# Shift and scale of the first modulation: from VectorE multiply-adds to TensorE column products

### What is the reference?

```python
c_act = jax.nn.silu(c)                                  # (1, 1024)
mod = (c_act @ w_ada[l] + b_ada[l])[:, None, :]         # (1, 1, 6144)
shift1, scale1, gate1, shift2, scale2, gate2 = jnp.split(mod, 6, axis=-1)
h = modulate(rmsnorm(x, norm1_w[l]), shift1, scale1)    # h * (1 + scale) + shift
proj = h @ w_in[l]                                      # the wide input projection
...
```

### What was edited?

- Groups 0 and 1 take no `condition` steps. `turn` multiplies each 128x128 square of a w_ada piece by a column of `c_act` on TensorE and accumulates in `ps_mod`: four pieces x four slices x eight column products. Groups 2 to 4 are as before.
- The four pieces have four places: the two buffers of before, and `spare`, which lies where h will be.
- The order on TensorE is pieces 0 and 1, the sum of squares, pieces 2 and 3, `product(0, 1)`.
- The order of loads is piece 0, x, weight blocks 0 and 1, pieces 1, 2 and 3, the mask, pieces 4 and 5. In the loop, pieces 6 to 9 are issued behind weight blocks 2 to 5 (before: pieces 4 to 9 behind blocks 2 to 7).
- The low parts of weight blocks 0 and 1, x times 1/rms and all low parts of h are made on VectorE; the copies of the core's own positions on ScalarE.

```diff
@@ block.sync
         def load_piece(n):
-            if n >= 2:
-                sp.wait_ge(acc_free, n - 1)
+            if n >= 6:
+                sp.wait_ge(acc_free, n - 5)
+            else:
+                sp.wait_ge(turned, PIECE * (n - 3))
             sp.dma_start(wa[:, n % 2], d["w_ada"][n // 2, n % 2]).then_inc(ld_a[n % 2], 16)
...
-        load_piece(0)
+        sp.dma_start(wa[:, 0], d["w_ada"][0, 0]).then_inc(ld_first[0], 16)
         for k in range(KD):
             sp.dma_start(xT(k), d["xT"][k]).then_inc(ld_x[k], 16)
-        for n in (1, 2):
-            load_piece(n)
         for s in range(2):
             sp.dma_start(raw[:, s], d["w_in"][s]).then_inc(ld[s], 16)
-        sp.wait_ge(acc_free, 2)
+        sp.dma_start(wa[:, 1], d["w_ada"][0, 1]).then_inc(ld_first[1], 16)
+        sp.dma_start(spare[:, 0:PIECE], d["w_ada"][1, 0]).then_inc(ld_first[2], 16)
         for k in range(PIECE):
-            sp.dma_start(wa[:, 1, k], d["w_ada"][1, 1][:, k]).then_inc(ld_last[k], 16)
+            sp.dma_start(spare[:, PIECE + k], d["w_ada"][1, 1][:, k]).then_inc(ld_last[k], 16)
+        sp.wait_ge(sum_done, KD - 1)
+        sp.dma_start(mask, d["mask"]).then_inc(ld_mask, 16)
+        for n in (4, 5):
+            load_piece(n)
...
         for n in range(N):
             sp.wait_ge(lo_done, n + 1)
             sp.dma_start(raw[:, n % 2], d["w_in"][n + 2]).then_inc(ld[n % 2], 16)
-            if n < 6:
-                load_piece(4 + n)
...
+            if n < 4:
+                load_piece(6 + n)
@@ block.scalar
                 act.activation(g.h_hi[:, k - 1], hf[:, (k - 1) % 2], ACT.Copy).then_inc(hh_done, 1)
+                act.activation(g.h_own[:, k - 1], hf[:, (k - 1) % 2, T0:S], ACT.Copy).then_inc(own_done, 1)
@@ block.gpsimd
-        low(0)
-        low(1)
-        pool.wait_ge(rstd_done, 1)
-        for k in range(KD):
-            pool.tensor_tensor(xT(k), xT(k), rstd[:], ALU.mult).then_inc(xn_done, 1)
-        for k in range(1, KD, 2):
-            pool.wait_ge(hh_done, k + 1)
-            pool.tensor_tensor(g.h_lo[:, k], hf[:, 1], as_f32(g.h_hi[:, k]), ALU.subtract).then_inc(hl_pool, 1)
@@ block.vector
-        for k in range(PIECE):
-            condition(0, k)
...
-        for k in range(PIECE, KD):
-            if k == KD - 2:
-                dve.wait_ge(std_done, 1)
-                dve.reciprocal(rstd[:], rstd[:]).then_inc(rstd_done, 1)
-            condition(0, k)
-        for k in range(KD):
-            condition(1, k)
+        for n in range(2):
+            low(n)
+        dve.wait_ge(std_done, 1)
+        dve.reciprocal(rstd[:], rstd[:]).then_inc(rstd_done, 1)
+        dve.wait_ge(rstd_done, 1)
+        for k in range(KD):
+            dve.tensor_tensor(xT(k), xT(k), rstd[:], ALU.mult).then_inc(xn_done, 1)
         dve.wait_ge(ld_small, 16 * 4)
-        dve.wait_ge(mod_done, 2)
+        dve.wait_ge(turned, 4 * PIECE)
...
-        for k in range(0, KD, 2):
-            masked(k)
-            masked(k + 1)
-            dve.wait_ge(hh_done, k + 1)
-            dve.tensor_tensor(g.h_lo[:, k], hf[:, 0], as_f32(g.h_hi[:, k]), ALU.subtract).then_inc(hl_dve, 1)
+        for k in range(KD + 1):
+            if k < KD:
+                masked(k)
+            if k:
+                remainder(k - 1)
@@ block.tensor
+        def turn(n, part, slices, landed):
+
+            pe.wait_ge(landed, 16)
+            for k in slices:
+                grp, row = n // 2, n % 2 * PIECE + k
+                for m in range(KD):
+                    mm = pe.matmul(ps_mod[:, grp * KD + m:grp * KD + m + 1], part[:, k, m * P:(m + 1) * P], g.c_act[:, row:row + 1],
+                                   start=n == 0 and k == 0 and m == 0, stop=n == 3 and row == KD - 1 and m == KD - 1,
+                                   skip_group_check=True)
+                mm.then_inc(turned, 1)
+
+        pe.wait_ge(c_done, 1)
+        turn(0, wa[:, 0], range(PIECE), ld_first[0])
+        turn(1, wa[:, 1], range(PIECE), ld_first[1])
         pe.wait_ge(ld_ones, 16)
         pe.wait_ge(sum_done, KD - 1)
...
         mm.then_inc(ss_done, 1)
-        columns(0)
-        columns(1)
+        turn(2, spare[:, 0:PIECE], range(PIECE), ld_first[2])
+        for k in range(PIECE):
+            turn(3, spare[:, PIECE:KD], (k,), ld_last[k])
         product(0, 1)
```

More of the change, by code:

```diff
@@ L110, in project_a @@
     wa, acc = ph.sb("wa", [P, 2, PIECE, D]), ph.sb("acc", [P, 2, D])
+    spare = g.spare
     sq, rstd = ph.sb("sq", [P, 2, S]), ph.sb("rstd", [P, S])
@@ L120, in project_a @@
     ld_small, ld_c, ld_x, ld_a = ph.sem("ld_small"), ph.sem("ld_c"), ph.sems("ld_x", KD), ph.sems("ld_a", 2)
-    ld_ones, ld_const, ld_last, ld_mask = ph.sem("ld_ones"), ph.sem("ld_const"), ph.sems("ld_last", PIECE), ph.sem("ld_mask")
+    ld_ones, ld_const, ld_mask = ph.sem("ld_ones"), ph.sem("ld_const"), ph.sem("ld_mask")
+    ld_first, ld_last, turned = ph.sems("ld_first", 3), ph.sems("ld_last", PIECE), ph.sem("turned")
     st = ph.sems("st", 2)
@@ L125, in project_a @@
     mod_done, step, xn_done, xs_done = (ph.sem(n) for n in ("mod_done", "step", "xn_done", "xs_done"))
-    hf_done, own_done, hh_done, hl_dve, hl_pool = (ph.sem(n) for n in ("hf_done", "own_done", "hh_done", "hl_dve", "hl_pool"))
+    hf_done, own_done, hh_done, hl_done = (ph.sem(n) for n in ("hf_done", "own_done", "hh_done", "hl_done"))
     hi_done, lo_done, mm_done, out_done = (ph.sem(n) for n in ("hi_done", "lo_done", "mm_done", "out_done"))
@@ L218, in _ @@
         split(1)
-        act.dma_start(mask, d["mask"]).then_inc(ld_mask, 16)
         act.wait_ge(step, 2)
@@ L243, in low @@
             s = n % 2
+            if n == 2:
+                pool.wait_ge(lo_done, 2)
             pool.wait_ge(hi_done, n + 1)
@@ L268, in condition @@
             dst, c_k = acc[:, grp % 2], g.c_act[:, k:k + 1]
[L269 to L272, removed]
+            done = (grp - 2) * KD + k
+            if k % PIECE == 0:
+                dve.wait_ge(ld_a[n % 2], 16 * (grp - 1))
             if k == 0:
-                if grp >= 2:
-                    dve.wait_ge(mod_done, grp - 1)
+                if grp >= 4:
+                    dve.wait_ge(mod_done, grp - 3)
                 ins = dve.tensor_scalar(dst, wa[:, 0, 0], c_k, None, ALU.mult)
             else:
-                dve.wait_ge(acc_done, grp * KD + k)
+                dve.wait_ge(acc_done, done)
                 ins = dve.scalar_tensor_tensor(dst, wa[:, n % 2, k % PIECE], c_k, dst, ALU.mult, ALU.add)
@@ L281, in condition, with low @@
             if k % PIECE == PIECE - 1:
-                dve.wait_ge(acc_done, PIECE * n + PIECE)
+                dve.wait_ge(acc_done, done + 1)
                 dve.sem_inc(acc_free, 1)
+        def low(n):
+            dve.wait_ge(hi_done, n + 1)
+            dve.tensor_tensor(w_lo[:, n], raw[:, n, 0:KD * P].rearrange("p (k m) -> p k m", k=KD), as_f32(w_hi[:, n]), ALU.subtract)
+            dve.tensor_copy(taps[:, n], raw[:, n, KD * P:BLK]).then_inc(lo_done, 1)
         def convolve(n):
@@ L297, in masked, with remainder @@
             if k >= 2:
-                dve.wait_ge((hl_dve, hl_pool)[k % 2], k // 2)
+                dve.wait_ge(hl_done, k - 1)
                 dve.wait_ge(own_done, k - 1)
             dve.scalar_tensor_tensor(hf[:, k % 2], mask, g.mod[:, k:k + 1], xT(k), ALU.mult, ALU.add).then_inc(hf_done, 1)
-            dve.wait_ge(hf_done, k + 1)
-            dve.tensor_copy(g.h_own[:, k], hf[:, k % 2, T0:S]).then_inc(own_done, 1)
-        dve.wait_ge(c_done, 1)
-        for k in range(PIECE):
-            condition(0, k)
+        def remainder(k):
+            dve.wait_ge(hh_done, k + 1)
+            dve.tensor_tensor(g.h_lo[:, k], hf[:, k % 2], as_f32(g.h_hi[:, k]), ALU.subtract).then_inc(hl_done, 1)
         for k in range(1, KD):
@@ L340, in _ @@
                 condition(*next(later))
-        dve.wait_ge(mod_done, 5)
+        dve.wait_ge(mod_done, 3)
         dve.tensor_tensor(g.mod[:, 2 * KD:5 * KD], ps_mod[:, 2 * KD:5 * KD], g.small["b_ada"][:, 2 * KD:5 * KD], ALU.add)\
@@ L359, in product @@
                 if 0 in blocks:
-                    pe.wait_ge((hl_dve, hl_pool)[k % 2], k // 2 + 1)
+                    pe.wait_ge(hl_done, k + 1)
                 for n in blocks:
@@ L372, in columns @@
         def columns(grp):
-            pe.wait_ge(acc_done, KD * (grp + 1))
+            pe.wait_ge(acc_done, KD * (grp - 1))
             for m in range(KD):
@@ L1941, in build @@
         g.chunk_decay = sb("chunk_decay", [P, 2, TILES, PAIRS])
+        early = Scope(nc, "early")
+        g.spare = early.sb("spare", [P, KD, D])
+        early.close()
         h1 = Scope(nc, "h1")
```

### What did one profiled run look like?

How to read it: one execution, slowest core, us unless ns; L and a number is a source line. 1 busy time by engine, 2 the same in 40 slices (tenths; PEclk the granted TensorE clock), 3 DMA queues, 4 the chain that set the end, 5 groups by cost and what they waited for, 6 DMA issues and landing times. The chain is left out here.

```text
span 855.2 us, 11616 instructions; the slowest of 8 cores (836.0 to 855.2 us)
## 1 busy us (share of the span) xinstructions
PE 694.7 (81%) x4595; PEld 603.8 (71%) x4595; DVE 403.6 (47%) x644; ACT 248.3 (29%) x487; POOL 103.9 (12%) x75
## 2 busy tenths in 40 slices
PE   0111989889989677989996878979879998999995
PEld 0011768887757565779885778979446898999995
DVE  2797988722433599422421122323266434754301
ACT  1402522434354123332430111115244301333200
POOL 0095532320002000000003000000043100000000
PEclk9999999868989899976997999989958998999998
DMA  8955047403968802880424999979660197998600
GB/s 215 329 182 221 1 157 271 139 26 88 253 173 195 165 25 57 148 190 26 99 74 114 250 239 202 217 172 333 215 243 0 37 326 275 285 358 301 225 2 26
DMA packets 141782, 146.47 MB, mean 171 GB/s; under 512 B 88544, under 2 KB 115744, under 8 KB 140448
## 3 DMA queue, kind: packets, MB, share of 16 engines
q1 hardware_dynamic: 141296, 144.15, 60.5%
q10 hardware_dynamic: 432, 1.57, 0.6%
HBM read 125.19 MB, written 20.51 MB: 170 GB/s over the span
## 5 line engine op out<-in xcount | busy, mean ns | idle before, releaser
L1027 PE MATMUL prep_ps_s<-h_hi,h_w_hi 128*128 128x512 f32 x256 | 110.8, 433 | 17.6 <-DVE prep_stage L884 10.3
L1027 PE MATMUL prep_ps_s<-h_lo,h_w_hi 128*128 128x512 f32 x256 | 106.5, 416 | 0.0
L1027 PE MATMUL prep_ps_s<-h_hi,h_w_lo 128*128 128x512 f32 x256 | 105.7, 413 | 0.0
L1881 PE MATMUL tail_ps_b<-tail_h,weights_ring 128*128 128x130 f32 x704 | 83.2, 281 | 2.4 <-DVE tail_h L1835 2.3
L1881 PEld LDWEIGHTS tail_ps_b<-tail_h,weights_ring 128*128 128x128 f32 x704 | 82.0, 195 | 3.7 <-issue 2.5
L1027 PEld LDWEIGHTS prep_ps_s<-h_hi,h_w_hi 128*128 128x128 f32 x256 | 51.6, 201 | 31.7 <-issue 8.3
L279 DVE SCALAR_TENSOR_TENSOR pa_acc<-pa_wa,c_act,pa_acc 128x1024 f32<-128x1024 f32 x35 | 68.1, 1946 | 6.7 <-DMA pa_wa<-w_ada_dram 4.9
L1399 PE MATMUL recur_ps_own<-h_own,weights_ring 128*128 128x130 f32 x448 | 61.6, 291 | 7.4 <-DMA weights_ring<-w_tail_dram 7.3
L1399 PEld LDWEIGHTS recur_ps_own<-h_own,weights_ring 128*128 128x128 f32 x448 | 58.2, 206 | 8.2 <-DMA weights_ring<-w_tail_dram 8.0
L1027 PEld LDWEIGHTS prep_ps_s<-h_hi,h_w_lo 128*128 128x128 f32 x256 | 51.5, 201 | 12.8
L1027 PEld LDWEIGHTS prep_ps_s<-h_lo,h_w_hi 128*128 128x128 f32 x256 | 51.6, 202 | 10.6
(11 more groups left out here) (244 smaller groups left out, 1136.3 us busy)
## 6 DMA issues: line engine op xcount, KB each, us to landing
weights_ring<-w_tail_dram SPq DMA_DIRECT2D x106, 512.0 KB, 8.7
pa_wa<-w_ada_dram SPq DMA_DIRECT2D x9, 2048.0 KB, 11.7
h_raw<-w_in_dram SPq DMA_DIRECT2D x25, 514.0 KB, 5.4
proj_dram<-prep_stage SPq DMA_DIRECT2D x16, 256.0 KB, 3.3
keys_dram<-prep_ring SPq DMA_DIRECT2D x8, 512.0 KB, 7.8
value_dram<-prep_ring SPq DMA_DIRECT2D x8, 512.0 KB, 3.8
recur_keys<-keys_dram SPq DMA_DIRECT2D x32, 128.0 KB, 5.9
recur_value<-value_dram SPq DMA_DIRECT2D x32, 128.0 KB, 6.4
```

Source lines behind the costliest of these rows:

```text
L1027: mm = pe.matmul(ps[half][:], w, h, start=q == 0 and i == 0, stop=q == KD - 1 and i == 2)
L1881: mm = pe.matmul(out_of(i, rhs.shape[-1]), g.ring[:, c % RING_T, j * P:(j + 1) * P], rhs[:, n], start=n == 0, stop=n == total - 1)
```

### How fast was the old version?

| what | before |
|---|---|
| median of 3 runs | 857.27 us (853.17 to 857.5) |
| the profiled execution, its own time | 856.52 us |
| its span, slowest core (core 3) | 855.2 us |
| spans of the 8 cores | 836.0 to 855.2 us |
| TensorE / VectorE / ScalarE / GpSimd busy | 81% / 47% / 29% / 12% |
| first matmul of `product(0, 1)` | 86.06 us |

### What was predicted before the run?

The prediction took TensorE's serial column products at the slow rate to bound the start: 857.3 us before, plus 6.5 us (5.0 start, 1.5 queued loads), gives 863.8 us. It stated 863.5 us, 80% range 855 to 870.

### What happened to the run time?

Run time went up by 0.69%.

| | before | after |
|---|---|---|
| median of 42 runs each | 857.47 us | 863.11 us |
| ratio, 95% interval | | 1.0069 (1.005 to 1.0088) |
| span of the profiled execution, slowest core | 855.2 us (core 3) | 859.4 us (core 7) |
| TensorE / VectorE / GpSimd busy | 81% / 47% / 12% | 86% / 43% / 7% |
| first wide product, mean of the 8 cores | 84.5 us | 86.3 us |

The change costs 0.69%, some 6 us.

What follows compares the result with a forecast made beforehand.

Steps and rivals of the forecast that it cites:

- The direction and the time: Whole kernel: slower than before with chance 0.69, at 863.5 us.
- The two terms of the sum: Added to 857.3 us: 5.0 us for the later first matmul and 1.5 us for weight blocks queued behind conditioning pieces.
- the line of loads: First stage: weight blocks 3 to 6 queue behind conditioning pieces, 1.5 us, an estimate.
- What bounds the start: Before the first matmul: TensorE gapless from the second piece's landing at 38.1 us; VectorE's chain, ending about 78, hides.
- That column products run at the slow rate: Column products for shift and scale: 0.446 us each, 14.3 us a piece, rather than 0.23 us each, 7.4 us a piece.
- The size of the start: First matmul of the first two blocks: at 91.1 us, 5.0 us later than before.
- That the shift reaches the end: Behind the first stage nothing changes, so the delay reaches the end: 857.3 + 6.5 = 863.8 us.
- The way to the other side: Clock rises under column products, 0.23 us each; first matmul about 78.5 us, kernel about 850 us; chance of faster 0.12.

### Why the time came out as predicted, and which terms did not

The main cause of the loss is the order of the loads. The conditioning pieces 6 to 9 (2 MB of w_ada each, for shift and scale factors that are used later) were issued two weight blocks earlier than before, each waits for VectorE to empty its place, and the weight blocks and the store behind it in SyncE's program wait with it. On core 7 block 5 was issued at 141.92 us, where core 3 of the kernel before had 118.55, and landed 10.4 us later behind 2 MB. TensorE stood ahead of it for 0.4 to 3.4 us, 2.1 us in the mean of the cores, and 1.2 us longer for the squares behind block 6. With the order of pieces 6 to 9 undone alone, the changed kernel took 1.0012 of the time before (0.9975 to 1.0049); with the new order of pieces 4 to 9 alone put into the old kernel, it took 1.0066 (1.0024 to 1.0108). The whole change measured 1.0069 (1.005 to 1.0088).

- **The direction and the time** were right: 863.5 us was forecast and 863.11 us measured. The two terms of the sum were not: 5.0 us for the start and 1.5 us for the line of loads were forecast; in the cores' means 1.8 us and 3.0 us were there by the end of the stage, and the two runs on the order put the line at 4.9 and 5.7 us of the time, each give or take about 3.6. In the profile of the changed kernel with the old order, whose code up to the first wide product is the same, the start came only 0.2 us later than before. The terms were wrong in opposite directions and their errors all but cancelled: that the time was hit to 0.4 us is luck.
- **What bounds the start**, TensorE without a gap from the landing of the second piece, was right; VectorE's own chain ended at 75.4 us (about 78 had been forecast) and was hidden, as said. With half of the column products of three pieces left out, the first wide product moved from 86.3 to 72.9 us and the kernel to 0.9893 of the time before.
- **That column products run at the slow rate** was right: 0.43 us each on core 7 through 13.81 and 27.30 us of them. That the reason is the clock was shown with wide products added: two column products took 0.50 us at full clock and 0.85 us at half. The Trainium skill, in "TensorE: Matmul & The Clock Gate", under "Part 1: The HAM clock gate", says that the clock follows how busy the engine has recently been; by the busy column alone this trace disagrees, since 27.30 us of gapless column products left the rate where it was.
- **The size of the start** was the term sized too large. On the slowest core of each profile the first wide product was forecast at 91.1 us and came at 87.78, 3.3 us earlier: three pieces of 32 products at 13.7 us and not 14.3 (1.9 us), the second piece landed at 37.66 us and not 38.1 (0.4), the sum of squares took 3.55 us up to the next product and not 3.75 (0.2), and from the last product to the first wide one it was 5.6 us and not 6.3 (0.7). The 0.446 us a product was 3.57 us divided by eight. A row's length runs on past the place where the next product could start: 13.81 us for 32 products, of which 13.67 went by until the next row began. Divided by eight, this last part weighs more; from start to start it is 0.43 us. Besides, three cores ran the 64 products of the last two pieces in 24.2 to 24.4 us and not 27.3, beginning at 0.22 us each right behind the wide products of the sum of squares.
- **The line of loads**, weight blocks queued behind conditioning pieces, was named and then given 1.5 us by guess: this is the term that was sized too small, against 3.0 us by the end of the stage and about 5 us of the time. The order could have been followed in the two programs: before, the piece ahead of weight block 5 needed only the first four of VectorE's later conditioning steps; after, it needs twelve, and only ten of them stand ahead of the convolution of block 2. The Trainium skill, in "DMA: Bandwidth & Descriptors", under "Queues, rings and completion order", says that each DMA engine takes the descriptors of a ring in their order; the trace agrees, with 10.4 us for a block of 514 KB behind 2 MB, where the median of the weight blocks was 5.4 us on core 3 before.
- **That the shift reaches the end** was right: with half of the column products of three pieces left out, 13.4 us at the start were 15 us at the end.
- **The way to the other side**, a clock that rises under the column products, did not happen: they ran at 0.42 to 0.43 us at the end of their stretch. Even wide products of 256 columns behind every two did not hold it up: all eight cores were at half in the end.

### What carries over to other kernels?

When a load is moved forward in an issuing engine's program, list what stands behind it and what its own wait depends on: a buffer that comes free late holds up every load behind it, at about 5 us here for pieces that nobody needed soon. What it costs is the sum of several short waits, and not the one that is easiest to see. Work taken off an engine gives nothing where the new owner is serial and slow: 96 one-column products took 41 us of TensorE here (3 x 13.8), and the start came 0.2 to 1.8 us later than with multiply-adds on VectorE. With the order of the loads put back, the whole exchange of work measured 1.0012 of the time before. A forecast that hits the time proves none of its terms; undo one part and put one part in alone.

### What did the runs show of the hardware?

- TensorE at 100% busy with one-column products for 27.3 us did not get the full clock, and lost it where it had it: on core 0 the pace went from 0.22 to 0.42 us a product within some 6 us behind the wide ones.
- A mix of two column products and two wide ones of 256 columns lost the full clock as well, after 5.6 us on core 5; on cores 1 to 3 it kept the full pace for 8 us and more (33 to 34 records in each 3 us from 44 to 53 us).
- The PEclk column can read 1.00 while the clock is half: on core 7, ahead of its first lower reading, it says 1.00 over 14 us in which the durations are those of half the clock.
- The same code ahead of the same place gave two lengths for pieces 2 and 3, 24.2 or 27.3 us, on three of eight cores in one profile and on six of eight in another.
